# Two diffusion-trunk layers on eight cores: the normalised convolution finished beside the last projections, with Silu, a sixth bank and shared key/value buffers

**Trace summary.** How to read it: one execution, slowest core, us unless ns; L and a number is a source line. 1 busy time by engine, 2 the same in 40 slices (tenths; PEclk the granted TensorE clock), 3 DMA queues, 4 the chain that set the end, 5 groups by cost and what they waited for, 6 DMA issues and landing times.

```text
span 1250.5 us, 22583 instructions; the slowest of 8 cores (1228.0 to 1250.5 us)
## 1 busy us (share of the span) xinstructions
PE 989.1 (79%) x8048; PEld 518.2 (41%) x8048; DVE 585.2 (47%) x1003; ACT 564.8 (45%) x865; POOL 104.4 (8%) x164
## 2 busy tenths in 40 slices
PE   0089999789887887841368888889939998999996
PEld 0044444445444443321244455445424444444443
DVE  1033353234454585363696645556621244353455
ACT  2056664453333336453566665777634314214110
POOL 3010000101010110011001120110000000000000
PEclk9999999999999999965558989999969999999998
DMA  9999750977665371159516696983393030311212
GB/s 179 143 197 232 194 173 22 256 231 232 185 190 158 69 196 61 56 118 183 183 37 135 176 186 150 222 209 111 111 265 114 1 135 18 118 68 68 84 52 84
DMA packets 97978, 175.22 MB, mean 140 GB/s; under 512 B 19464, under 2 KB 65688, under 8 KB 96464
## 3 DMA queue, kind: packets, MB, share of 16 engines
q0 software_dynamic: 56528, 82.35, 30.0%
q1 hardware_dynamic: 41344, 91.45, 24.8%
HBM read 152.89 MB, written 52.46 MB: 164 GB/s over the span
## 4 chain that ended last, share of the span: by engine, by line
PE 59%; DMA 10%; DVE 9%; ACT 9%; issue 7%; another core or an unknown queue 4%; DVEq 0%; POOL 0%; SPq 0%; ACTq 0%; POOLq 0%
PE psd L939 11%; PE psd L930 10%; PE psd L1103 7%; PE psd L1133 7%; PE psb L1054 6%; PE psd L1092 4%; PE psd L1006 4%; PE psd L1025 3%; DMA XY<-xs 2%; DMA XY<-ebias 2%; DVE QKT L1433 2%; ACT TMP L1217 2%; ACT TMP L1220 2%; DVE TNB L1502 2%
## 5 line engine op out<-in xcount | busy, mean ns | idle before, releaser
L1277 ACT ACTIVATE PT<-psd 128x768 bf16<-128x768 f32 (+1 forms) x236 | 174.0, 773 | 85.0 <-PE psd L1006 82.4
L930 PE MATMUL psd<-HT,W0B 128*128 128x512 bf16 (+2 forms) x672 | 145.4, 366 | 7.9 <-DVE QKT L1433 7.9
L1092 PE MATMUL psd<-REG,ZGA 128*128 128x512 bf16 x400 | 90.7, 389 | 2.7 <-DVE ZGA L1601 2.7
L930 PEld LDWEIGHTS psd<-HT,W0B 128*128 128x128 bf16 x672 | 62.4, 99 | 72.5 <-issue 13.0
L939 PE MATMUL psd<-WAR,HT 128*128 128x512 bf16 x400 | 90.0, 387 | 1.8 <-DVE HT L1381 1.2
L1103 PE MATMUL psd<-ZGA,REG 128*128 128x512 bf16 x384 | 90.8, 383 | 0.0
L1133 PE MATMUL psd<-WO,ZGA 128*128 128x512 bf16 x384 | 85.5, 384 | 3.2 <-DVE ZGA L1621 3.2
L1433 DVE SCALAR_TENSOR_TENSOR QKT<-psd,PRM,TMP 128x512 bf16<-128x512 f32 (+2 forms) x56 | 39.9, 712 | 94.4 <-ACT TMP L1220 94.2
L1006 PE MATMUL psd<-WAR 64*128 64x128 bf16 x792 | 57.8, 243 | 33.2 <-ACT PT L1277 27.6
L939 PE MATMUL psd<-W0B,HT 128*128 128x512 bf16 x280 | 74.0, 422 | 11.6 <-DVE QKT L1433 11.6
L1549 DVE TENSOR_TENSOR PT<-PT,ET 128x1280 bf16<-128x1280 bf16 (+1 forms) x68 | 54.9, 807 | 57.4 <-ACT PT L1277 57.4
(11 more groups left out here) (156 smaller groups left out, 1555.1 us busy)
## 6 DMA issues: line engine op xcount, KB each, us to landing
WAR<-sW SPq DMA_DIRECT2D x34, 480.0 KB, 5.1
sY<-XY POOLq DMA_DIRECT2D x25, 512.0 KB, 4.0
REG<-xs SPq DMA_DIRECT2D x19, 512.0 KB, 8.3
XY<-xs SPq DMA_DIRECT2D x17, 512.0 KB, 5.8
YR<-sY SPq DMA_DIRECT2D x16, 512.0 KB, 5.9
XY<-ebias POOLq DMA_DIRECT2D x8, 832.0 KB, 8.1
REG<-w_ada POOLq DMA_DIRECT2D x12, 512.0 KB, 9.9
ys<-YR POOLq DMA_DIRECT2D x12, 512.0 KB, 2.9
```

The source lines that it names most:

```text
L930: mm = pe.matmul(ps[:, :N], lhsT=w[:, k, col:col + 128], rhs=hT[:, k, :N], start=(k == 0), stop=(k == 7))
L1092: mm = pe.matmul(ps[:, :], lhsT=H1[s % 2][:, k, jj * 128:(jj + 1) * 128], rhs=WUT[:, 4 * n:4 * n + 4, k * 128:(k + 1) * 128], start=(k == ...
L1277: act.activation(out=pt[:, :, 3 * gi:3 * gi + k, :].rearrange("p h a b -> p h (a b)"), in_=bank_s.tile(*lab)[:, :, :k * 128], func=AF.Exp) ...
```

**Starting point.**

| what | value |
|---|---|
| median of 3 runs | 1249.59 us (1249.18 to 1255.85) |
| the profiled execution's own time | 1252.03 us |
| span of its slowest core (6) | 1250.5 us |
| spans of the other cores | 1228.0 to 1249.1 us |
| busy on core 6: PE / DVE / ACT | 989.1 / 585.2 / 564.8 us |
| DMA | 175.22 MB, 140 GB/s over the span |

**Task.**

```python
h = rms_norm(x, norm_g) * (1 + scale) + shift
a, b, ga, q, k, v, gb = split(h @ w_in)
q, k = rms_norm per head
u = a * sigmoid(b)
y_conv = silu(layer_norm(depthwise_conv31(u) + conv_b, ln_g, ln_b))
# prompts: plain attention; samples: 8x16 clamped window with a relative bias,
# plus 512 cached context keys, in one softmax
y_att = attention(q, k, v)
z = concat(y_conv * silu(ga), y_att * silu(gb))
x = x + gate * (z @ w_out)
```

**Modification.** Seven edits:

1. `LT` moves from phase B into the `V`/`GB` part of phase A's stages. ACT computes Silu of the affine in one instruction, DVE multiplies once into `ZGA`; the other two DVE instructions go. Its banks are `bank_v`.
2. `GB` becomes one Silu on ACT that writes `GBT`; its DVE product goes. `GB` now stands before `V`.
3. `bank_a` has six banks.
4. Keys and values share four buffers `KV32`.
5. The bias table has -10000 where the mask was 0, so `ET` is one Exp; mask load and product go.
6. Halving the taps moves to the second stage of `order_a1`, their store behind POOL's `W0B` loads.
7. Phase B's second list is dealt anew: `OP` starts among the prompts, an `MB` stands at every second place, `CL` stands behind the last `XR` load.

The new labels of `order_a2` come out so: all 35 `CV` are done after the first place of stage 2 (the fifth stage), its next eleven places have three `LW` each, `LR` and six `LX` follow, and `LT` fills the first eight places of stages 3 (14 of them) and 4 (12); the last two `LT` stand at the very end, behind the last `QB`.

```diff
@@ order_a2
-        work = [[("V", s, jj)] for jj in range(len(tiles))] + [[("GB", s, c)] for c in range(4)] + [[("SV", s), ("QM", s, 0)]]
+        work = [[("GB", s, c)] for c in range(4)] + [[("V", s, jj)] for jj in range(len(tiles))] + [[("SV", s), ("QM", s, 0)]]
+        first_qm = len(work) - 1
...
-            if (i > 1 or (i == 1 and w >= 9)) and g < NGRP and w % 5 in (0, 2, 4):
+            if (i > 1 or (i == 1 and w >= 9)) and g < NGRP and w % 3 != 2:
...
             elif g == NGRP:
-                out += ln[:2]
-                ln = ln[2:]
+                n = lts = 0
+                while ln and n < 4:
+                    if ln[0][0] == "LT" and (w >= first_qm or lts == 2):
+                        break
+                    if ln[0][0] == "LR" and w <= first_qm:
+                        break
+                    if ln[0][0] == "LW" and n == 3:
+                        break
+                    lts += ln[0][0] == "LT"
+                    n += 1
+                    out.append(ln.pop(0))
@@
+def norm_work():
+    work = [("LW", w) for w in range(33)] + [("LR",)]
+    done = 0
+    for g in range(7):
+        last = conv_cols(g)[1][-1][0]
+        work += [("LX", w) for w in range(done, last + 1)] + [("LT", g, c) for c in range(4)]
+        done = last + 1
+    return work
@@ order_b
-    mods = [[("MB", m)] for m in range(len(MODS1))]
+    mods = sum([[[("MB", m)], []] for m in range(len(MODS1))], [])
...
-    out = spread(att_steps(0, 8), lt_steps((0, 1)) + ets + lt_steps((2, 3)))
-    out += spread(att_steps(8, 12), lt_steps((4, 5, 6)) + out_steps(0, 6))
-    out += spread(att_steps(12, 16), after_tiles(out_steps(6, 11), mods, 2))
+    out = spread(att_steps(0, 8), [[]] * 4 + ets + out_steps(0, 3))
+    out += spread(att_steps(8, 12), after_tiles(out_steps(3, 10), mods[:14], 1))
+    out += spread(att_steps(12, 16), after_tiles(out_steps(10, 14), mods[14:], 2))
     out += [("RS",)]
-    out += spread(att_steps(16, 20), after_tiles(out_steps(11, 16), w1, 1))
-    out += spread(att_steps(20, 24), after_tiles(out_steps(16, 21), cw, 2))
-    out += spread(att_steps(24, 25), out_steps(21, 23))
-    out += [("CL",), ("T2", 24)]
+    out += spread(att_steps(16, 20), after_tiles(out_steps(14, 18), w1, 1))
+    out += spread(att_steps(20, 24), after_tiles(out_steps(18, 22), cw, 2))
+    out += spread(att_steps(24, 25), out_steps(22, 23))
+    out += [("T2", 24)]
     last = out_steps(23, 25)
-    for st in last[:-1]:
+    out += last[0] + last[1] + [("CL",)]
+    for st in last[2:-1]:
         out += st
@@ buffers and banks
-    K32 = [sb(ea, f"K32{i}", [512]) for i in range(2)]
-    V32 = [sb(ea, f"V32{i}", [512]) for i in range(2)]
+    KV32 = [sb(ea, f"KV32{i}", [512]) for i in range(4)]
...
-    bank_a = ring("bank_a", PSF[0:5])
+    bank_a = ring("bank_a", PSF[0:6])
@@ POOL
-        pool.wait_ge(*cwh_done.of("CWH"))
-        pool.dma_start(out=sW, in_=CWB).then_inc(*cw_out.landed("CW"))
         pool.wait_ge(*mod0_mm.of("mod0"))
         for g in range(4):
             pool.dma_start(out=W0B[:, :, g * 512:(g + 1) * 512], in_=...)
+        pool.wait_ge(*cwh_done.of("CWH"))
+        pool.dma_start(out=sW, in_=CWB).then_inc(*cw_out.landed("CW"))
...
-        pool.dma_start(out=EM[:], in_=emask).then_inc(*em_in.landed("EM"))
...
-            if lab == ("LT", 6, 3):
-                pool.wait_ge(*lt_mm.of(6, 3))
+            if lab == ("ET", 7):
                 for m in range(3):
                     mod1_load(m)
@@ ACT
+            elif kind == "GB":
+                act.activation(out=GBT[i % 2][:, 0:N // 128, c, :], in_=bank_a.tile("GB", s, c)...,
+                               func=AF.Silu).then_inc(*gb_done.up(s, c))
+            elif kind == "LT":
+                act.wait_ge(*lt_mm.of(grp, c))
+                act.wait_ge(*tmp_free[nta - 4])
+                bank_v.frees(sn_done, "LT", grp, c)
+                act.activation(out=TMP[nta % 4][:, :N], in_=bank_v.tile("LT", grp, c)[:, :N], func=AF.Silu,
+                               scale=SM[:, LG + c:LG + c + 1], bias=SM[:, LB + c:LB + c + 1]).then_inc(*sn_done.up(grp, c))
...
-                act.activation(out=EB[h % 2][:], in_=EB[h % 2][:], func=AF.Exp).then_inc(*eb_exp.up(h))
+                act.activation(out=ET[:, h, :, :]..., in_=EB[h % 2], func=AF.Exp).then_inc(*et_done.up(h))
@@ DVE
-        dve.wait_ge(*cw_in.of("CW"))
-        dve.tensor_scalar(out=CWB, in0=CWB, scalar1=0.5, scalar2=None, op0=ALU.mult).then_inc(*cwh_done.up("CWH"))
         for lab in ORDA:
             if kind == "NX":
+                if s == 1 and jj == 0:
+                    dve.wait_ge(*cw_in.of("CW"))
+                    dve.tensor_scalar(out=CWB, in0=CWB, scalar1=0.5, ...).then_inc(*cwh_done.up("CWH"))
...
+            elif kind == "LT":
+                dve.wait_ge(*sn_done.of(grp, c))
+                dve.scalar_tensor_tensor(out=ZGA[:, c, col:col + N], in0=TMP[tmp][:, :N], scalar=0.5, in1=ZGA[:, c, col:col + N],
+                                         op0=ALU.mult, op1=ALU.mult).then_inc(*zc_done.up(grp, c))
...
-                    if tg >= 2:
-                        dve.wait_ge(*store_vo[tg % 2].of(tg - 2))
+                    if tg >= 4:
+                        dve.wait_ge(*store_kv[tg % 4].of("K", tg - 4))
```

More of the change, by code:

```diff
@@ L120, in order_a2 @@
     g = m = 0
-    ln = sum(norm_steps(), [])
+    ln = norm_work()
     for i, s in enumerate(A2):
@@ L226, in conv_cols @@
     return 1024 + 98 * w0, [(12 + w0 + i, 98 * i, 98) for i in range(min(5, 21 - w0))]
-def norm_steps():
-    return [[("LW", w)] for w in range(33)] + [[("LR",)]] + [[("LX", w)] for w in range(33)]
-def lt_steps(grps):
-    return [[("LT", g, c)] for g in grps for c in range(4)]
+def norm_work():
[6 more added lines that the diff above has]
+    return work
 def after_tiles(steps, extra, each):
@@ L762, in pool_program @@
                     pool.dma_start(out=dst[:, g0:g0 + N // 128, :, :], in_=QKT[n % 3][:, 0:N // 128, :, :]).then_inc(*store_qk[n % 3].landed(n))
-        for ring in (store_qk, store_v, store_gb, store_vo, store_ko):
+        for ring in (store_qk, store_v, store_gb, store_kv):
             for st in ring:
@@ L893, in pe_program @@
                 continue
+            if kind == "LT":
+                _, grp, c = lab
+                col, parts = conv_cols(grp)
+                if c == 0:
+                    if grp == 0:
+                        pe.wait_ge(*fl_in.of("FL"))
+                    pe.wait_ge(*lx_done.of(parts[-1][0]))
+                if free := bank_v.vacant():
+                    pe.wait_ge(*free)
+                ps = bank_v.take("LT", grp, c)
+                for w, c0, n in parts:
+                    mm = pe.matmul(ps[:, c0:c0 + n], lhsT=UW[:, w, c * 128:(c + 1) * 128], rhs=FLIP[:, 0:n], start=True, stop=True)
+                mm.then_inc(*lt_mm.up(grp, c))
+                continue
             if kind not in ("U", "GA", "V", "GB", "QM", "QB", "KT"):
@@ L959, in pe_program @@
                 mm.then_inc(*cw_mm.up(k, n))
-            elif kind == "LT":
-                _, grp, c = lab
-                col, parts = conv_cols(grp)
-                if c == 0:
-                    if grp == 0:
-                        pe.wait_ge(*fl_in.of("FL"))
-                    pe.wait_ge(*lx_done.of(parts[-1][0]))
-                if free := bank_o.vacant():
-                    pe.wait_ge(*free)
-                ps, _ = bank_o.take("LT", grp, c)
-                for w, c0, n in parts:
-                    mm = pe.matmul(ps[:, c0:c0 + n], lhsT=UW[:, w, c * 128:(c + 1) * 128], rhs=FLIP[:, 0:n], start=True, stop=True)
-                mm.then_inc(*lt_mm.up(grp, c))
             elif kind == "MB":
@@ L1189, in act_program @@
                 a.then_inc(*h_lo.up(s, pr))
-            elif kind in ("U", "GA", "GB"):
+            elif kind == "GB":
+                _, s, c = lab
+                N, i = width("GB", s), POS[s]
+                act.wait_ge(*mm_a.of("GB", s, c))
+                if i >= 2 and c == 0:
+                    act.wait_ge(*store_gb[i % 2].of(A2[i - 2]))
+                bank_a.frees(gb_done, "GB", s, c)
+                act.activation(out=GBT[i % 2][:, 0:N // 128, c, :], in_=bank_a.tile("GB", s, c)[:, :N].rearrange("p (j t) -> p j t", t=128),
+                               func=AF.Silu).then_inc(*gb_done.up(s, c))
+            elif kind == "LT":
+                _, grp, c = lab
+                N = conv_cols(grp)[1][-1][1] + conv_cols(grp)[1][-1][2]
+                act.wait_ge(*lt_mm.of(grp, c))
+                act.wait_ge(*tmp_free[nta - 4])
+                bank_v.frees(sn_done, "LT", grp, c)
+                act.activation(out=TMP[nta % 4][:, :N], in_=bank_v.tile("LT", grp, c)[:, :N], func=AF.Silu, scale=SM[:, LG + c:LG + c + 1],
+                               bias=SM[:, LB + c:LB + c + 1]).then_inc(*sn_done.up(grp, c))
+                tmp_free.append(zc_done.of(grp, c))
+                nta += 1
+            elif kind in ("U", "GA"):
```

(5 more changed lines are left out.)

108 lines of the change are left out of this document (34 added, 74 removed).

**After the run.** Faster: a run takes 4.6% less time than it did.

The changed kernel takes 1196.49 us in the median of four runs, the kernel before 1252.49: ratio 0.954, 95% interval 0.9473 to 0.9608. The profiled execution took 1191.88, span 1190.3 on core 0, against 1252.03 before: 60.2 us less. The forecast was 63 less and 1187 us; the median of all four lies 9.5 above it and that of the three 4.9, both inside its range.

A forecast was written before the change was run, and what follows sets the result against it. It took PE to bound most stages, with waits in phase A's second half and little PE work early in phase B. Terms -9 - 19 - 9 - 31 + 5 = -63 gave 1187 us, range 1158 to 1215.

The forecast's parts named there:

- the sixth bank: Phase A's second half: PE's waits on the product into `QKT` shrink as the bank ring loosens; -30 us (-18 to -39.6).
- the four buffers: Phase A's second half: keys and values no longer wait for the store of two tiles ago; -8 us (-3 to -12).
- the convolution's end in phase A: Phase A's second half: 28 added `LT` cost +7.5, waits for `LX` +10 (together +8 to +32), the tail +1.5 us.
- taps out of the way: Kernel start: DVE no longer waits for the taps, first projection at 60.5 instead of 69.40; -9 us (-3 to -15).
- I take one, 6.5: Kernel start: the second stage's `x` tiles delay the weights by one weights load, 6.5 us, between 0 and 13.
- the bias table: Start of phase B: 3.5 us less queue and 5.7 less DVE on the return path; -9 us (-3 to -14).
- the rest of phase B: Last table part to last output projection: fewer `LT`, fuller clock, 298.7 to 268 us; -31 (-11 to -50).
- its share of 0.897: Rest of phase B: PE's busy share from 664.2 to 912.4 us kept, so 236 us of PE take 263.
- `CL`: End of phase B: `y0` loads issued later, behind the last `XR`, become the late ones; +5 us (-4 to +12).
- less what they no longer share: End of phase B: an unsized deduction from the `y0` loads' delay of 5 at issue plus 2.5 for `XR`.
- the first three: Rivals: phase A's second half stays 323 (1206 us, 0.15); start doesn't move (1196, 0.10); phase B keeps its pace (1207, 0.10).
- The slower one: Rival on ACT: Silu among Ln and Exp forces 97 extra table loads, 124 us, giving 1311; chance 0.03.

The follow-up runs named there:

- e3: The changed kernel with five banks in `bank_a` instead of six; ratio 0.9744 to the kernel before.
- e7: The changed kernel with the four shared key and value buffers split into two for keys and two for values; ratio 0.9582.
- e9: e5 with the convolution's normalisation dealt more evenly in phase A's second half, same work; ratio 0.9275.
- e1: The changed kernel with the second stage's `x` tile loads held until the second part of `W0A` has landed; ratio 0.9444.
- the other six: Profiles of six versions with the changed kernel's start (e2, e3, e4, e6, e7, e12); first projection at 62.5 to 63.1 us.
- e12: The changed kernel with a 416 KB load and a DVE product put back beside the bias table; two runs, 1188.97 and 1190.79 us.
- e4: The changed kernel with the `WO0` and context key and value loads moved behind the eighth part of the bias table; ratio 0.9539.
- e8: e5 with e4's load order and the first output projections dealt later among the prompts; ratio 0.9324.
- e11: e10 with `WO0` and context loads behind the bias table and output projections later, as in e8; 1147.39 us, ratio 0.9171.
- e10: e9 with the first three weights of layer 1's modulation (1.5 MB) loaded in phase A; ratio 0.9204.
- e6: The changed kernel with phase B's second list dealt as before, `LT` places empty, `CL` still behind the last `XR`; ratio 0.9671.
- e2: The changed kernel with `CL` put back ahead of the last two tiles' output projections; ratio 0.9412.
- e5: The changed kernel with the edits of e1 and e2 together; ratio 0.9334.

**Why the prediction was right or wrong.**

*Right: the sixth bank and the four buffers.* -30 and -8 were taken; e3 and e7 measure 30.3 and 8.2. Both were read from waits that name their releaser, in a stage whose idle PE time (58.6) was larger than the two together. That the bank's size came out to 0.3 us is luck in part: the waits on the product fell by 23.2 (39.6 to 16.4), and by e3 9.4 of the 30.3 are PE's busy time, for which the forecast had no term. `L920`'s successor still waits 6.5 on the product, not under 5, and a turn is 2.22 and not 2.1; of the 16.4, 6.5 fell into the stage in which DVE is full.

*Right in place, slightly short in size: the convolution's end in phase A.* If the terms add up, -17.1 and the two above leave about +21 for it and the tail, against +19; the `GB` edit lies in the same remainder and wasn't taken out by itself. e9 shows that 13.0 of them are order and not work: three pairs of statistics to a place, `LT` right behind its `LX`, two `LT` at the end. The forecast had named all three.

*Wrong in size: taps out of the way.* -9 was taken, with 6.5 for the tiles of the second stage in front of the weights. e1 measures 11.9 for them against the one profile of the changed kernel and about 10.4 against the other six, inside the forecast's 0 to 13. So the start moved by 5 to 7, and without the tiles it moves by 17.0 (69.5 to 52.5). The step that failed is "I take one, 6.5": the four tiles were weighed as one load of weights, and by the bytes that the trace counts they are two (four of 512 KB against 1024 KB). The tiles slow the modulation's weights, which stood in POOL's queue long before them (the last at 46.87 and not 40.01). The Trainium skill (DMA: Bandwidth & Descriptors, Queues, rings and completion order) has each DMA engine take turns between queues with work; the trace agrees.

*Too large as a term of time: the bias table.* The last Exp is 9.6 us earlier and the product behind it gone, some 11.5 in all, near the forecast. But e12 brings product and load back at 3.4 to 5.7 us of phase B, about half of the 9, and e4 and e8 make the table another 21 to 22 earlier for nothing. The forecast counted time on the way to the table as time of the kernel; here the next transfer of the stretch came due in its place. It names DMA's 0.79 there and gives it no term. That bytes bound the stretch is likely (DMA at 0.91, and e11's gain) and not shown by itself: e10 moves 1.5 MB away and gains 1.5 us of phase B.

*Wrong in size the other way: the rest of phase B.* -31 was taken, measured is -36.8. Over the eight cores PE's busy time there fell from 252.8 to 233.5, 19.3 in place of the forecast's 19.7 (10.7 for `LT`, 11 for the clock, 2 back), and e6 shows 11.2 for the new dealing's part of it. The term that was mis-sized is PE's idle time: it fell from 42.2 to 24.6, where the forecast left 32 by its share of 0.897 and the 5 for short chains. Of the 42.2 before, 14.2 were waits for `LT`'s line 1502 and 6.7 for the modulation's weights; both are gone.

Together phase B is 46.4 shorter, with 40 forecast: a table term that was too large and a remainder that was too small partly cancelled. In the whole sum the start, the second half and the stop came out 2 to 8 us worse than forecast and the rest of phase B and phase C 3 to 6 better. That the total is within 6 of the forecast is luck to that extent.

*Wrong in size: `CL`.* The direction and what comes last (`y0` and no longer `XR`) were right; the term was +5 with an upper bound of 12, measured +12.7 against the kernel before. e2 puts the move itself at 18.6 of stop, 6.7 of which phase C gives back. The step that failed is "less what they no longer share": on the two profiled cores the loads took 5.5 longer and not less, 25.6 against 20.1, beside `BND`, `WO1`, two stores and the next four tiles. The runs also show that a shorter stop is not all won: where the stop is 6 to 8 us, phase C takes 316 to 318; at 12.5 it takes 314; at 24 to 26 it takes 311 to 313. That fits the -3.3 in phase C, which no step of the forecast had.

*The rivals.* Phase A's second half is 305 and not 323, the start moved, and phase B gained more than forecast, so none of the first three came; the start's is the nearest, as the tiles took more than half of what the taps gave. The slower one needed 49 more table loads; there are 31 in all, against 33 before, seven of them Silu's in phase A (about eight were forecast). The first `GB` runs at 214.10 right behind the tanh of phase A's first half without a load. The last of Silu's loads starts at 515.30, the Exp before it ends at 515.28, and Silu starts at 516.60. The Trainium skill (ScalarE: Activation LUTs, What ACT_TABLE_LOAD costs) puts a drain of about 1.38 us beside each load of a different set; here the trace shows the load alone.

```profile
514.65 0.63 ACT L1246 ACTIVATE TMP<-TMP 128x512 f32<-128x512 f32 x1
515.30 1.28 ACT L1212 ACT_TABLE_LOAD   x1
516.60 0.76 ACT L1212 ACTIVATE TMP<-psb,SM 128x98 f32<-128x98 f32 x2
```

*Open.* No run puts `LT` back into phase B or `GB` back to tanh; what these two edits are worth is read from waits, busy time and remainders. With held tiles phase A's first half is 2 to 4 us longer than before. In e1 and e5 that is mostly PE waiting for DVE's normalisation and `HT`: over the eight cores PE is idle 3.9 and 4.2 us there, 1.5 before. In e9 and e10 some 2.7 us of it are busy time of PE, and no run takes that apart. Whether another order of `WO0`, the context and the table would empty the start of phase B further wasn't tried.

**What to carry to other kernels.**

The two waits on another engine or a store, in a stage where PE had idle time to give, were priced from the trace within a microsecond here. The waits for loads were not, because the next transfer of the stretch took the place of the one that was taken away; there, count the bytes of the stretch and ask what comes due next. When a buffer's reload is freed early, ask which transfer it will run beside: two megabytes fetched too soon cost about 10 us here. And when work is moved into a stage with room, deal it so that no engine gets a burst and no consumer stands right behind its producer; here that was worth 13 of the some 21 us that the move had cost. A stage read from one profile of one execution moved by 1.5 us with nothing changed (64.4 against 62.5 to 63.1), so small terms want a second profile.
